# Queries stored by residue of 16, and attention sums in banks by half and parity

### What does this kernel compute?

```python
DILATED_PATTERNS = ((128, 1), (512, 4), (2048, 16))   # (window, dilation); blocks of 128; 8 heads of 64
...
a = rms_norm(h, mix_norm_g)
proj = a @ w_in                          # u_pool | q | k | v, 512 columns each
qh = rms_norm(split(q), q_norm_g) * 64 ** -0.5
kh = rms_norm(split(k), k_norm_g)
for window, dil in DILATED_PATTERNS:     # query t looks at t - i*dil, i = 0..window/dil
    scores = q_block @ [k_prev_block, k_block].T + bias(distance)   # 128 x 256, masked
    p = exp(scores);  l = p.sum();  acc = p @ [v_prev_block, v_block]
o = sum(acc) / sum(l)                    # over the three patterns
h = x + concat(pool_mixer(u_pool), o) @ w_out
h = h + relu(rms_norm(h) @ w_up) ** 2 @ w_down
```

### What was edited?

Queries inside each run of 128 are put down in another order when they are evicted (four groups of 32; in each, by residue of 16, in runs of 8), so that the 128 queries of a dilation-16 block are 16 runs of 8 neighbours and no longer single elements with a step of 4. The table's columns follow, in more and smaller activations, and the result is put back to the old order by the last product on GpSimd. The four banks of sums now each hold one half of the chunk (1024 queries) and one parity of the residue. A value matmul of dilation 16 is two of 64 columns, not four of 32; one of dilation 1 is two of 64, not one of 128; one of dilation 4 stays one of 128. The dilation-16 units stand between the halves, as units 8 to 15. Banks are emptied two at a time after units 15 and 23. Loads of V and the second query load, and the units that carry the fill work, move with it (projections to unit 166, output projection and MLP from unit 194).

```diff
-    units = [(2, -1, [(2 * i, 0), (2 * i + 1, 0)]) for i in range(8)]
+    units = []
     for g in range(4):
+        if g == 2:
+            units += [(2, -1, [(2 * i, 0), (2 * i + 1, 0)]) for i in range(8)]
...
-    out.append((first + 8 if pi else 0, "VL2", dict(c=c, j=j, use=pi, free=first + 8 if pi else 0)))
+    ql1 = out.pop()
     for g in range(-1, 4):
-        fr = first + 8 + 4 * (min(g + 1, 3) + 1)
+        if g == 2:
+            out.append((first + 16 if pi else 0, "VL2", dict(c=c, j=j, use=pi, free=first + 16 if pi else 0)))
+        fr = first + (4, 8, 20, 24, 24)[g + 1]
         out.append((fr if pi else 0, "VL1", dict(c=c, j=j, g=g, use=pi, free=fr if pi else 0)))
+    out.append(ql1)
...
-            if s >= 8 and s % 4 == 3:
-                on = P.bump("o_ln")
-                P.bump("o_cp")
-                P.add("ON", H=H, hh=hh, g=g, i=i, on=on, pair=H // 2)
-                if hh:
+            if s in (15, 23):
+                half = s == 23
+                for par in range(2):
+                    on = P.bump("o_ln")
+                    P.bump("o_cp")
+                    P.add("ON", H=H, hh=hh, half=int(half), par=par, i=i, pair=H // 2)
+                for g in ((2 * half, 2 * half + 1) if hh else ()):
...
-    fill = spread(proj[6:], 0, 160)
-    fill += [(154, kv_end), (155, early), (186, joined)] + spread(items[:cut], 190, 386)
+    fill = spread(proj[6:], 0, 166)
+    fill += [(160, kv_end), (161, early), (190, joined)] + spread(items[:cut], 194, 386)
...
-        v = t.rearrange("p (b c) -> p b c", b=4)
-        o = 128 * (r % 4) + r // 4
-        return v[:, :, o:o + 125:4]
+        v = t.rearrange("p (b r h l m) -> p b r h l m", b=4, r=4, h=4, l=4)
+        return v[:, :, r % 4, :, r // 4, :]
...
+    def sums(h, par):
+        return bank(4 + 2 * h + par).rearrange("p (n r h l m) -> p n r h l m", n=2, r=2, h=4, l=4)
+    def halves(t, h, par):
+        return t.rearrange("p (b r q a) -> p b r q a", b=4, r=2, q=2)[:, 2 * h:2 * h + 2, :, par, :]
+    def nat(t):
+        return t.rearrange("p (x m l) -> p x l m", m=8, l=4)
+    def qord(t):
+        return t.rearrange("p (x l m) -> p x l m", l=4, m=8)
...
-                        t = e.matmul(o if p == 1 else r4(o), lhsT=lhsT, rhs=rhs, start=True, stop=True)
+                        o = o.rearrange("p (b h m) -> p b h m", b=4, h=4) if p == 2 else r4(o) if p == 0 else o
+                        t = e.matmul(o, lhsT=lhsT, rhs=rhs, start=True, stop=True)
...
                         if p == 2:
-                            for b4 in range(4):
...
-                                o = 128 * (r % 4) + r // 4
-                                t = e.matmul(bank(4 + b4)[:, o:o + 125:4], lhsT=lhsT, rhs=pt[:, c0 + 32 * b4:c0 + 32 * b4 + 32],
-                                             start=first, stop=False, skip_group_check=True)
-                        elif p == 0:
-                            o = r4(bank(4 + n // 4))[:, :, 32 * (n % 4):32 * (n % 4) + 32]
-                            t = e.matmul(o, lhsT=lhsT, rhs=r4(pt[:, c0:c0 + 128]), start=False, stop=False, skip_group_check=True)
+                            par = r % 2
+                            for h in range(2):
...
+                                o = sums(h, par)[:, :, r % 4 // 2, :, r // 4, :]
+                                x = pt[:, c0 + 64 * h:c0 + 64 * h + 64].rearrange("p (n h m) -> p n h m", n=2, h=4)
+                                t = e.matmul(o, lhsT=lhsT, rhs=x, start=first, stop=h == 0 and s == 15 and wh == 1, skip_group_check=True)
+                        elif p == 0:
+                            x = pt[:, c0:c0 + 128].rearrange("p (r q x) -> p r q x", r=2, q=2)
+                            for par in range(2):
...
+                                o = bank(4 + 2 * (n // 8) + par).rearrange("p (n r h x) -> p n r h x", n=2, r=2, h=4)[:, n // 4 % 2, :, n % 4, :]
+                                t = e.matmul(o, lhsT=lhsT, rhs=x[:, :, par, :], start=first, stop=False, skip_group_check=True)
                         else:
-                            t = e.matmul(bank(4 + n)[:, 128 * r:128 * r + 128], lhsT=lhsT, rhs=pt[:, c0:c0 + 128],
+                            o = 256 * (n % 2) + 128 * (r // 2)
+                            t = e.matmul(bank(4 + 2 * (n // 2) + r % 2)[:, o:o + 128], lhsT=lhsT, rhs=pt[:, c0:c0 + 128],
...
-                e.activation(out=dst, in_=src, func=AF.Exp).then_inc(S["t_exp"], 1)
+                for l in range(4 if p < 2 else 0):
+                    d = dst.rearrange("p h (r l m) -> p h r l m", r=4, l=4)[:, :, :, l, :]
+                    steps = [[-8, 4], [-128, 8]] if p == 0 else [[-256, 4], [-32, 8]]
+                    lo = -32 * l if p == 0 else -8 * l
+                    t = e.activation(out=d, in_=bass.AP(src.tensor, at + lo, [list(src.ap[0]), [1, 4]] + steps), func=AF.Exp)
...
-                    e.tensor_tensor(out=raw[k["z"] % 4], in0=bank(bk), in1=rstd[b % 2], op=ALU.mult).then_inc(S["mb%d" % bk], 1)
+                    o, x, y = raw[k["z"] % 4], bank(bk), rstd[b % 2]
+                    if what == "q":
+                        o, x, y = qord(o), nat(x), nat(y)
+                    e.tensor_tensor(out=o, in0=x, in1=y, op=ALU.mult).then_inc(S["mb%d" % bk], 1)
...
-                    ew.wait_ge(S["y_mul"], 4 * (k["pair"] - 1) + g + 1)
+                    ew.wait_ge(S["y_mul"], 4 * (k["pair"] - 1) + 2 * half + 2)
-                e.activation(out=rden[n0:n0 + 64, g * 512:(g + 1) * 512], in_=bank(4 + g)[d0:d0 + 64, :],
-                             func=AF.Ln).then_inc(S["o_ln"], 1)
+                src = bank(4 + 2 * half + par)[d0:d0 + 64, :].rearrange("p (b r a) -> p b r a", b=2, r=2)
+                e.activation(out=halves(rden, half, par)[n0:n0 + 64], in_=src, func=AF.Ln).then_inc(S["o_ln"], 1)
...
-                e.tensor_tensor(out=ys[y % 2], in0=num[:, g * 512:(g + 1) * 512], in1=rden[:, g * 512:(g + 1) * 512],
+                e.tensor_tensor(out=nat(ys[y % 2]), in0=qord(num[:, g * 512:(g + 1) * 512]), in1=qord(rden[:, g * 512:(g + 1) * 512]),
```

More of the change, by code:

```diff
@@ L397, in ex @@
                         P.add("OY", pair=H // 2, j=j, c=c, g=g, y=y, on=on)
-                    pend.append([1, ex])
+                    pend.append([1 + g % 2, ex])
             for ld in [x for x in loads if x[0] <= i + 1 and (x[2]["c"] == 1 or P.n.get("kv_end"))]:
@@ L824, in pe @@
                         if p == 2:
-                            for b4 in range(4):
+                            par = r % 2
+                            for h in range(2):
+                                first = h == 1 and s == 8 and wh == 0
+                                if first and H:
+                                    ew.wait_ge(S["o_ln"], 4 * (H - 1) + 3 + par)
+                                    ew.wait_ge(S["o_cp"], 4 * (H - 1) + 3 + par)
+                                o = sums(h, par)[:, :, r % 4 // 2, :, r // 4, :]
[4 more added lines that the diff above has]
+                            for par in range(2):
@@ L826, in pe @@
                                 first = s == 0 and b == 0 and wh == 0
                                 if first and H:
-                                    ew.wait_ge(S["o_ln"], 4 * (H - 1) + b4 + 1)
-                                    ew.wait_ge(S["o_cp"], 4 * (H - 1) + b4 + 1)
-                                o = 128 * (r % 4) + r // 4
-                                t = e.matmul(bank(4 + b4)[:, o:o + 125:4], lhsT=lhsT, rhs=pt[:, c0 + 32 * b4:c0 + 32 * b4 + 32],
-                                             start=first, stop=False, skip_group_check=True)
-                        elif p == 0:
-                            o = r4(bank(4 + n // 4))[:, :, 32 * (n % 4):32 * (n % 4) + 32]
-                            t = e.matmul(o, lhsT=lhsT, rhs=r4(pt[:, c0:c0 + 128]), start=False, stop=False, skip_group_check=True)
-                        else:
-                            t = e.matmul(bank(4 + n)[:, 128 * r:128 * r + 128], lhsT=lhsT, rhs=pt[:, c0:c0 + 128],
-                                         start=False, stop=s % 4 == 3 and b == 1 and wh == 1, skip_group_check=True)
+                                    ew.wait_ge(S["o_ln"], 4 * (H - 1) + 1 + par)
@@ new lines, in pe @@
+                                    ew.wait_ge(S["o_cp"], 4 * (H - 1) + 1 + par)
+                                o = bank(4 + 2 * (n // 8) + par).rearrange("p (n r h x) -> p n r h x", n=2, r=2, h=4)[:, n // 4 % 2, :, n % 4, :]
+                                t = e.matmul(o, lhsT=lhsT, rhs=x[:, :, par, :], start=first, stop=False, skip_group_check=True)
+                        else:
+                            o = 256 * (n % 2) + 128 * (r // 2)
+                            t = e.matmul(bank(4 + 2 * (n // 2) + r % 2)[:, o:o + 128], lhsT=lhsT, rhs=pt[:, c0:c0 + 128],
+                                         start=False, stop=s == 23 and wh == 1, skip_group_check=True)
@@ L933, in act @@
                 at = src.offset + 127 * 8 + hg * 4
```

(21 more changed lines are left out.)

### What does the profiler show before the change?

One profiled execution on the slowest core, in us unless ns is written; L12 is line 12 of the kernel. 1 busy time (PEld: TensorE's weight loads), 2 busy tenths in 40 slices (PEclk: granted clock), 3 DMA queues, 4 the chain that ended last, 5 costly groups with the idle time before them and its releaser, 6 DMA issues.

```text
span 1757.7 us, 32698 instructions; the slowest of 8 cores (1739.2 to 1757.7 us)
## 1 busy us (share of the span) xinstructions
PE 1618.9 (92%) x10640; PEld 861.1 (49%) x10824; DVE 775.0 (44%) x1241; ACT 689.5 (39%) x1157; POOL 223.0 (13%) x194
## 2 busy tenths in 40 slices
PE   4997986788788689999999999999999999999999
PEld 1443434555555555555555555554444444444444
DVE  2476654667665745434434453352232331331330
ACT  3656754464656645434432443251131131121220
POOL 2333444333322200000000010010000000000000
PEclk8999998989889889999999999999999999999999
DMA  8799958665636776786574664366565665665553
GB/s 181 194 178 161 149 125 187 117 167 109 155 74 162 242 157 196 205 226 194 161 231 151 220 197 148 128 194 194 176 214 184 205 196 175 220 178 182 164 160 120
DMA packets 167840, 306.62 MB, mean 174 GB/s; under 512 B 36608, under 2 KB 74624, under 8 KB 164800
## 3 DMA queue, kind: packets, MB, share of 16 engines
q1 hardware_dynamic: 161104, 272.61, 51.3%
q0 software_dynamic: 5280, 31.61, 12.2%
q10 hardware_dynamic: 1296, 0.31, 0.1%
HBM read 290.93 MB, written 64.01 MB: 202 GB/s over the span
## 4 chain that ended last, share of the span: by engine, by line
PE 81%; DMA 7%; issue 3%; ACT 3%; DVE 3%; SPq 2%; POOL 0%; ACTq 0%; DVEq 0%; POOLq 0%; another core or an unknown queue 0%
PE ps L861 25%; PE ps L870 25%; PE ps L767 11%; PE ps L846 6%; PE ps L804 6%; DMA mixs<-arena 5%; PE ps L831 3%; PE ps L837 1%; DVE arena L1106 1%; DMA arena<-xT 1%; PE ps L835 1%; PE ps L740 1%; ACT arena L945 1%; SPq L1285 1%; PE ps L773 1%
## 5 line engine op out<-in xcount | busy, mean ns | idle before, releaser
L870 PE MATMUL ps<-arena 128*128 128x512 bf16 x1995 | 451.9, 379 | 2.8
L861 PE MATMUL ps<-arena 128*128 128x512 bf16 x1993 | 444.7, 380 | 3.1 <-issue 0.2
L870 PEld LDWEIGHTS ps<-arena 128*128 128x128 bf16 x2048 | 199.8, 98 | 233.2
L767 PE MATMUL ps<-arena 128*128 128x512 bf16 (+1 forms) x1227 | 304.3, 395 | 9.9 <-DVE arena L1045 3.2
L861 PEld LDWEIGHTS ps<-arena 128*128 128x128 bf16 x2048 | 199.7, 98 | 231.7 <-issue 1.6
L1132 DVE TENSOR_TENSOR arena<-arena 128x512 bf16<-128x512 f32 x256 | 177.9, 695 | 256.8 <-ACT arena L976 256.6
L976 ACT ACTIVATE arena<-ps 128x512 f32<-128x512 f32 x256 | 152.9, 597 | 346.9 <-PE ps L861 346.0
L1106 DVE TENSOR_TENSOR arena<-arena 128x512 bf16<-128x512 bf16 x384 | 202.7, 544 | 192.5 <-ACT arena L945 182.3
L945 ACT ACTIVATE arena<-ps 128x512 bf16<-128x512 f32 x384 | 207.7, 593 | 129.4 <-PE ps L804 122.9
L767 PEld LDWEIGHTS ps<-arena 128*128 128x128 bf16 x1280 | 127.2, 103 | 154.8 <-issue 34.7
L804 PE MATMUL ps<-arena 128*128 128x128 bf16 x1536 | 157.8, 250 | 16.2 <-ACT arena L945 10.1
(11 more groups left out here) (68 smaller groups left out, 972.1 us busy)
## 6 DMA issues: line engine op xcount, KB each, us to landing
arena<-wup_bf SPq DMA_DIRECT2D x256, 256.0 KB, 3.2
arena<-wdn_bf SPq DMA_DIRECT2D x256, 256.0 KB, 3.2
arena<-wo_bf SPq DMA_DIRECT2D x64, 256.0 KB, 3.4
arena<-xT SPq DMA_DIRECT2D x8, 2048.0 KB, 9.3
out<-arena SPq DMA_DIRECT2D x64, 256.0 KB, 2.2
arena<-vsc SPq DMA_DIRECT2D x72, 192.0 KB, 5.5
arena<-vsc SPq DMA_DIRECT2D x16, 768.0 KB, 7.2
arena<-xT POOLq DMA_DIRECT2D x22, 512.0 KB, 11.2
```

Of the source, the lines that this page charges most:

```text
L767: t = e.matmul(o, lhsT=lhsT, rhs=rhs, start=kt == 0, stop=kt == 7)
L861: t = e.matmul(bank(k["bank"]), lhsT=wring[k["wt"] % NW][:, j, :], rhs=cT[:, j, :], start=j == 0, stop=j == 7)
L870: t = e.matmul(bank(k["bank"]), lhsT=wring[k["wt"] % NW][:, j, :], rhs=ffT[:, 8 * q + j, :], start=q + j == 0, stop=q == 3 and j == 7)
```

### How long did it take before?

| | |
|---|---|
| median of 3 runs | 1756.43 us |
| the profiled execution's own time | 1759.26 us |
| its span, slowest core | 1757.7 us |
| spans of the 8 cores | 1739.2 to 1757.7 us |
| TensorE (PE) matmuls busy | 1618.9 us, 92% |
| VectorE (DVE) busy | 775.0 us, 44% |
| ScalarE (ACT) busy | 689.5 us, 39% |
| GpSimd (POOL) busy | 223.0 us, 13% |
| chain that ended last | PE 81%, DMA 7%, issue 3%, ACT 3%, DVE 3% |

### What did the forecast say?

TensorE was taken as the bound beside the MLP, but not alone beside the projections. Savings of 12 and 6 us, plus 2 to 4 from scheduling, less 2, made about 20 us: 1732 us, range 1702 to 1754.

### Did it help?

Faster: a run takes 1.2% less time than it did.

The changed kernel took 1734.33 us (median of 4 runs, 1732.81 to 1741.93); the kernel before took 1757.5 us, now with four runs. The ratio is 0.9882, 95% interval 0.9859 to 0.9906: 1.2% faster, about 21 us. One of those four runs, 1800.46 us, fell in a slower state of the chip that some executions of any kernel show, and all ratios in this document leave such runs out.

A forecast was written before the change was run, and what follows sets the result against it.

The forecast's parts named there:

- the sum of 20 us: Attention: 12 us saved beside the MLP, 6 beside the projections, 2 to 4 from scheduling, less 2 of side costs.
- The open term: Dilation-16 score matmuls, 0.97 against 0.45 us per eight: query step as cause gives near 1711 us (40%); keys, nothing.
- the likeliest case: Attention: value matmuls and small schedule terms save about 20 us, score matmuls add nothing; predicted 1732 us.
- the foretold price: Dilation-16 value matmuls: 64 columns take 29 to 33 ns, so sixteen take 0.47 to 0.53 us instead of 0.93.
- half of the value saving there (6 us): First eight heads, beside the projections: perhaps half of the net TensorE saving on value matmuls shows, 6 us.
- better spread fill work and no wait for all four banks at a head's start: Attention schedule: moved fill units and banks no longer all awaited when a head starts, 2 to 4 us gained.
- The feared side costs: Attention: doubled emptying of banks, smaller table activations and strided query evictions, put at 2 us lost.
- strongest way to no gain: Projection half: emptying two banks in a row delays exponentials, strided operands slow VectorE's evictions; saving eaten, 1760 us.

### Why was the prediction right, and where it was not?

The forecast was 1732 us, range 1702 to 1754; measured were 1734.33. The direction and the size were right, but that the middle was hit so closely is luck: two errors cancelled. A saving on score matmuls that the sum of 20 us had left out came, and the first half of attention, which the sum had gaining, lost time. In what follows heads 1-8 is the stretch from the first score matmul to the first output projection of the MLP, heads 9-16 the one from there to the last score matmul.

**The main cause of the gain is the order of the queries.** Put alone into the kernel before, it gave 1730.38 us, ratio 0.9863, as much as the whole change (0.9882); taken out of the changed kernel it left 1770.5 us, ratio 1.0074. It acts twice. Eight score matmuls of dilation 16 read queries in runs of 8 in place of a step of 4 and take 0.49 to 0.54 us, not 0.97; and the value matmuls can write their sums in runs of 8.

**The open term was left out of the likeliest case and came.** The prediction saw that scores of dilation 16 take 0.97 us and others 0.45, and that either the step of 4 of the queries or the step of 16 of the keys could do it; it gave the queries 40%, and for that case a time near 1711 us. It was the queries: keys keep their step, and the price fell to 0.52. The time was 1734.33 all the same, 23 us above what the prediction had for this case. The Trainium skill, "SBUF — State Buffer", Specifications (TRN2), says that full bandwidth needs at least two hits in a line of 16 bytes, and that each cross to a new line pays a penalty. A query step of 4 two-byte numbers makes two hits a line and the key step of 16 makes one, so by the first half of the rule the keys would be to blame and the changed kernel would have kept the 0.97 us. The traces disagree with that half on both operands: the query step cost 121 against 59 to 67 ns a matmul, and the key step, still there, adds at most 11 ns to the 56 of the others. The second half fits the queries, but the page gives no size for the penalty.

**The value matmuls came out at the foretold price, for a reason that was missing.** The prediction put a 64-column matmul at 29 to 33 ns from the times of 32 and 128 columns; it is 29. But with the write step of 4 kept (the run at 1770.5 us), the same matmul takes 56 ns, and the new banks save nothing. The old 29 ns of a 32-column matmul had been set by its strided write in part: in runs of 8 it takes 25. The Trainium skill, "PSUM — Partial Sum Buffer", Specifications (TRN2), says that any non-contiguous pattern slows matmuls significantly; the step of 4 agrees, at 56 against 29 ns. Runs of 8 with gaps between them do not: 16 matmuls of 64 columns take 0.47 us with runs of 8 in dilation 16 and with runs of 32 in dilation 1, and 8 of 128 columns without a gap take 0.45.

**Where TensorE is the bound, the accounting nearly held.** In heads 9-16 the sum is 32 pairs times 0.46 for the values and 0.45 for the scores, less 32 times 0.02 for the split of dilation 1: 28.5 us. Measured were 29.8, but this cut gives the changed kernel two pairs of units fewer. Counted from the score matmuls of unit 190 in both kernels, the gain is 24.0. Doubling the score matmuls of dilation 16 there cost 16.0 us for 16 us of work.

**What failed is the first half of attention.** The prediction kept half of the value saving there (6 us), and put "better spread fill work and no wait for all four banks at a head's start" at 2 to 4 us gained. Measured, heads 1-8 grew by 9.4 us; up to unit 190, so without the move of the border, by 4.4. Kernels that differ in one part give the sum: the order of the queries alone took 5.2 us off heads 1-8, the later fill added 12.7 to that kernel, and the rest of the change another 1.9.

The first error is the share of a saving that comes through. TensorE lost some 28 us of work at full clock there too (an estimate, the same sum as above). But it does not set the pace beside the projections by itself: 16 us of added score matmuls lengthened the stretch by 5.8 us, and the 26.9 us that came back when the query order was taken out lengthened it by 4.5. So a sixth to a third shows, not half. The remainder is idle time and a lower granted clock (in 300 us of core 0 TensorE was busy for 236.6 us at 0.90 before and for 219.5 at 0.88 after).

The second is the fill work put later, which was a loss and no gain. With the projections spread over 160 units again and the MLP started at unit 190, the changed kernel's ratio was 0.9826, heads 1-8 were 11.8 us shorter and heads 9-16 only 2.4 us longer. Adding the later fill to the kernel with the query order alone cost the like, 12.7 us against 4.5. On balance that is 9.4 and 8.2 us. All of it stands at the score matmuls of unit 190 already (9.5 and 8.0 us), so it is the wider spread of the projections that costs, not the later MLP: a pair of units beside projections takes 3.7 us whether they are spread over 80 pairs or 83, and a pair without them 2.3 to 2.5. Why the thinner spread makes no pair shorter stays open.

The rest of the change, banks and 64-column matmuls, gained 9.6 to 11.7 us in heads 9-16 and lost 1.9 to 2.8 in heads 1-8, where it too saves TensorE work. What costs there was not found.

**The feared side costs are small.** The prediction's strongest way to no gain was that slower query evictions and two banks emptied in a row eat the saving. Query evictions do take 0.38 us longer each, 32 times; with plain evictions the kernel took 1737.5 us, ratio 0.9889, no better. The order of units and the wait for four banks at a head's start, taken together, are worth nothing measurable (1731.54 us, ratio 0.9864, with the old order of units). Emptying two banks in a row was in every kernel with the new banks and has no run of its own.

### What carries over to other kernels?

When a small matmul costs more than its columns, look at the innermost step of what it reads and of what it writes before cutting it otherwise: storing the moving operand in short runs was worth more here than halving the number of matmuls, and the halving paid only because the output was in runs too. Price a saving by the stretch it falls in, and check with the same work added there: 16 us of matmuls were 16.0 us in one stretch and 5.8 in another. And treat a shift of the schedule that comes along with a change as a change of its own: this one cost 8 to 9 us and hid in a good total.

### What did the runs show of the hardware?

- A matmul of 128 columns that reads its moving operand with a step of 4 bf16 numbers takes about 121 ns at a clock of 1.00 (0.97 us for eight), in runs of 8 about 59 to 67 ns (0.47 to 0.54), and in longer runs 56 ns (0.45). The step of 16 numbers of its weights is the same in the first two and adds at most the difference to 56.
- A matmul of 64 columns that writes f32 sums with a step of 4 takes 56 ns, in runs of 8 it takes 29. One of 32 columns takes 29 ns with the step and 25 in runs of 8, so in runs of 8 half the columns save only 4 ns.
- VectorE's product of a PSUM and an SBUF operand over 512 f32 numbers takes about 0.69 us, and about 0.38 us more when it reads both with a step of 4 and writes in runs of 8 (80 evictions took 66.5 us with 32 of them permuted, 54.4 with none).
- With TensorE less busy over the same 300 us (219.5 in place of 236.6 us), its granted clock was lower, 0.88 in place of 0.90; by the median of the cores, over 300 us from the first score matmul, 219.8 us at 0.88 in place of 240.4 at 0.92. That the one causes the other was not tested.
